# Decoder block, last stage: the gate product as seven half-size products, and the norm factor of p applied ahead of its product

## The diff under test

- The 32 tiles become 16 units (rp, hf): two feature tiles by two runs of 512 tokens. Each makes seven products of 8 matmuls in place of eight, with sums and differences of weight blocks (`gate_sums`, in place and in `eG`) and of operand blocks (`gate_operands`, in place in the loaded operand and in three more blocks of 8 KB).
- The units run (0,0), (1,0), (0,1), (1,1), then both halves of each further rp. Unit i uses four banks for its products; its projections use the four banks of the unit before.
- ScalarE copies three partial products out of PSUM, GpSimd adds two of them and applies the rstd of h to half of the gates, VectorE does the rest of the combination.
- p is multiplied by its rstd in the output-projection stage and stored in bfloat16 (`pnbuf`); `r3` falls away.
- `h3` is added to and stored in place; the `o3` buffers fall away.
- The loads of the second token half no longer wait for the last store of `vbuf`, each waits for its own chunks.

```diff
+            for i, (rp, hf) in enumerate(units):                     # TensorE
+                V11, V6, V7, V22, V1, V2, V5 = uG[hf]
+                W, E, slot = wp[rp % 3], eG[rp % 2], wpp[rp % 3]
+                P, Q, X, Y = [4 * (i % 2) + c for c in range(4)]
+                PR, QR, XR, YR = [4 - 4 * (i % 2) + c for c in range(4)]
...
+                w.wait_ge(s_gsum, 2 * rp + 2)
+                w.wait_ge(s_guc, 4 * hf + 4)
+                settle(P)
+                product(P, lambda k: W[:, k, 128:256], V11, True, False)
+                settle(Q)
+                product(Q, lambda k: W[:, 8 + k, 0:128], V22, True, False)
+                w.wait_ge(d_pn, 32)
+                proj(PR, 2, 1)
+                proj(QR, 1, 2)
+                w.wait_ge(s_gsnap, 3 * i + 1)
+                product(P, lambda k: W[:, 8 + k, 128:256], V5, False, True)
+                w.wait_ge(s_gsnap, 3 * i + 2)
+                product(Q, lambda k: W[:, k, 0:128], V2, False, True)
                 if i == 0:
                     w.wait_ge(s_eaccv, 2)
                     v_sums(1, 6)
+                settle(X)
+                product(X, lambda k: E[2][:, k, :], V1, True, False)
+                settle(Y)
+                product(Y, lambda k: E[0][:, k, :], V6, True, True)
+                proj(YR, 3, 3)
+                proj(XR, 0, 4)
+                w.wait_ge(s_gsnap, 3 * i + 3)
+                product(X, lambda k: E[1][:, k, :], V7, False, True)
...
+            def gate_operands(hf, part):                             # VectorE
+                w.wait_ge(d_v[2 * hf + part], 64)
+                a11, a21, a12, a22, V1, V2, V5 = [v[:, 4 * part:4 * part + 4, :] for v in uG[hf]]
+                dve.tensor_tensor(out=V1, in0=a11, in1=a22, op=ALU.add)
+                dve.tensor_tensor(out=V2, in0=a21, in1=a22, op=ALU.add)
+                dve.tensor_tensor(out=V5, in0=a11, in1=a12, op=ALU.add).then_inc(s_guc, 1)
+                w.wait_ge(s_guc, 4 * hf + 2 * part + 1)
+                dve.tensor_tensor(out=a21, in0=a21, in1=a11, op=ALU.subtract)
+                dve.tensor_tensor(out=a12, in0=a12, in1=a22, op=ALU.subtract).then_inc(s_guc, 1)
...
+                    if hf == 1 and n == 14:
+                        gate_sums(0)
+                    if hf == 1 and n in (12, 13):
+                        gate_operands(0, n - 12)
...
+            for i, (rp, hf) in enumerate(units):
...
+                if i > 0:
+                    finish_11(i - 1)
+                    times(i - 1, 2, 3, 3, 3)
+                    times(i - 1, 1, 2, 0, 4)
+                nxt = 1 if i == 0 else rp + 1 if i >= 3 and i == last_unit[rp] and rp < 7 else None
+                if nxt is not None:
+                    gate_sums(nxt)
+                w.wait_ge(s_gp, 7 * i + 3)
+                w.wait_ge(s_g34, 2 * i + 1)
+                dve.tensor_tensor(out=s4, in0=s3, in1=P, op=ALU.subtract).then_inc(s_gd, 1)
...
+                gated(i, 3, 2)
+                w.wait_ge(s_gp, 7 * i + 4)
+                gated(i, 4, 1)
+                if i < 2:
+                    gate_operands(1, i)
+                times(i, 3, 0, 2, 1)
+                times(i, 4, 1, 1, 2)
...
             w.wait_ge(s_dn, 64)
-            for gk in range(4):
+            for gk in (0, 2, 1, 3):
                 load_v(1, gk)
```

More of the change, by code:

```diff
@@ L486, in build_nc @@
         acc2 = at(200, [128, HT], F32)
[L488 to L492, removed]
+        pT32 = at(120, [128, 2, S], F32)
+        pTn = at(156, [128, 2, S], BF16)
+        uG = [[at(o + 8 * i, [128, 8, 512], BF16) for i in range(7)] for o in (0, 100)]
+        uGv = [at(o, [128, 32, 512], BF16).rearrange("p (a b) c -> p a b c", a=4, b=8) for o in (0, 100)]
+        wp = [at(o, [128, 16, 256], BF16) for o in (156, 56, 172)]
+        eG = [[at(o, [128, 8, 128], BF16) for o in oo] for oo in ((168, 170, 97), (91, 93, 95))]
+        wpp = [at(88 + i, [128, 2, 256], BF16) for i in range(3)]
+        pTb = at(64, [128, 2, S], BF16)
         r2 = [at(164, [128, HT], F32), acc2]
[L494 to L497, removed]
+        h3 = [at(72 + 4 * i, [128, HT], F32) for i in range(4)]
+        gt = [[at(o, [128, 512], F32) for o in oo] for oo in ((184, 186, 188, 190, 198), (180, 182, 192, 194, 196))]
         maskb = cb[:, 0:128]
@@ L511, in O_of @@
             return psall[:, b0 * 512:(b0 + 2) * 512].rearrange("p (a b) -> p a b", a=4, b=256), b0
-        order = [(nb * 4 + n2, hf) for nb in range(4) for hf in (0, 1) for n2 in range(4)]
+        units = [(0, 0), (1, 0), (0, 1), (1, 1)] + [(rp, hf) for rp in range(2, 8) for hf in range(2)]
+        last_unit = {rp: max(i for i, u in enumerate(units) if u[0] == rp) for rp in range(8)}
         H1C = [6, 5, 5]
@@ L851, in tensor @@
                             mm.then_inc(s_wdh, 1)
[L852 to L889, removed]
@@ new lines, in tensor, with product, proj @@
+            for i, (rp, hf) in enumerate(units):
[3 more added lines that the diff above has]
+                PR, QR, XR, YR = [4 - 4 * (i % 2) + c for c in range(4)]
+                def product(bank, lhs, u, first, done):
+                    for k in range(8):
+                        mm = pe.matmul(ps[bank], lhsT=lhs(k), rhs=u[:, k, :], start=first and k == 0, stop=done and k == 7,
+                                       skip_group_check=True)
+                    mm.then_inc(s_gp, 1)
+                def proj(bank, c, reader):
+                    settle(bank)
+                    for kc in range(2):
+                        t0 = hf * HT + c % 2 * 512
+                        mm = pe.matmul(ps[bank], lhsT=slot[:, kc, c // 2 * 128:c // 2 * 128 + 128], rhs=pTb[:, kc, t0:t0 + 512],
+                                       start=kc == 0, stop=kc == 1)
+                    mm.then_inc(s_pp, 1)
+                    free[bank] = (s_tm, 4 * i + reader)
+                w.wait_ge(s_gsum, 2 * rp + 2)
[11 more added lines that the diff above has]
+                product(Q, lambda k: W[:, k, 0:128], V2, False, True)
@@ L1063, in scalar, with snap, sigmoid @@
                         act.activation(out=sqE, in_=h1[n % 3], func=AF.Square).then_inc(s_esq, 1)
-            for v in range(64):
-                if v == 2:
-                    v_rstd(1, 6)
-                w.wait_ge(s_sgs, v + 1)
-                act.activation(out=sg[v % 4], in_=sg[v % 4], func=AF.Sigmoid).then_inc(s_sig, 1)
+            def snap(i, k, idx):
+                w.wait_ge(s_gp, 7 * i + idx)
+                act.activation(out=gt[i % 2][k], in_=ps[4 * (i % 2) + (0, 1, 2)[k]], func=AF.Copy).then_inc(s_gsnap, 1)
+            def sigmoid(i, k):
+                act.activation(out=gt[i % 2][k], in_=gt[i % 2][k], func=AF.Sigmoid).then_inc(s_sig, 1)
+            for i in range(16):
+                if i > 0:
+                    w.wait_ge(s_gr, 2 * i - 1)
+                    sigmoid(i - 1, 2)
+                if i < 2:
+                    for q in ((1, 2), (0,))[i]:
+                        w.wait_ge(d_h1s[q], 32 * H1C[q])
+                    for q in range(2 * i):
+                        w.wait_ge(d_us[q], 256)
+                    w.wait_ge(s_dn, 64)
+                    w.wait_ge(s_eaccv, 2 * i)
+                else:
+                    w.wait_ge(s_out, 4 * (i - 2) + 4)
+                snap(i, 0, 1)
+                if i > 0:
+                    w.wait_ge(s_gr, 2 * i)
+                    sigmoid(i - 1, 1)
+                snap(i, 1, 2)
+                for v, k in ((1, 3), (2, 4)):
+                    w.wait_ge(s_gg, 2 * i + v)
+                    sigmoid(i, k)
+                if i == 0:
+                    v_rstd(1, 6)
+                snap(i, 2, 5)
+            w.wait_ge(s_gr, 31)
+            sigmoid(15, 2)
+            w.wait_ge(s_gd, 65)
+            sigmoid(15, 1)
         def vector(dve):
@@ L1245, in vector @@
                                           op=ALU.add).then_inc(s_h, 1)
+                    if oi in (6, 7, 8, 9):
+                        t0 = (oi - 6) * 512
+                        w.wait_ge(d_pt, 16)
+                        w.wait_ge(s_rs, oi - 5)
+                        for kc in range(2):
+                            dve.tensor_tensor(out=pTn[:, kc, t0:t0 + 512], in0=pT32[:, kc, t0:t0 + 512], in1=rstd3[:, t0:t0 + 512],
+                                              op=ALU.mult).then_inc(s_pn, 1)
                     if n == 15:
@@ new lines, in gated, with times @@
+            def gated(i, k, c):
+                hf, bank = units[i][1], 4 * (i % 2) + (0, 1)[k - 3]
+                t = c % 2
+                w.wait_ge(s_rs, hf * 2 + t + 9)
+                dve.tensor_tensor(out=gt[i % 2][k], in0=ps[bank], in1=r2[hf][:, t * 512:t * 512 + 512], op=ALU.mult).then_inc(s_gg, 1)
+            def times(i, k, bank, c, v):
+                n = 2 * units[i][0] + c // 2
+                w.wait_ge(s_sig, 4 * i + v)
+                w.wait_ge(s_pp, 4 * i + v)
```

(137 more changed lines are left out.)

84 lines of the change are left out of this document (35 added, 49 removed).

## The program it belongs to

```python
h = h + concat(A, B) @ w_out                                  # attention
u2 = rms_norm(h, g_ffn)
h = h + (silu(u2 @ w_gate) * (u2 @ w_up)) @ w_down            # channel mixer
gate = sigmoid(rms_norm(h, g_ple) @ w_ple_gate)               # 2048 x 2048 weights
h = h + gate * rms_norm(p @ w_ple_proj, g_ple_out)            # p: 2048 x 256
```

## Baseline

| what | value |
|---|---|
| device time, median of 3 (lowest to highest) | 3154.28 us (3152.99 to 3154.81) |
| profiled execution: span of the slowest core (all cores) | 3159.5 us (3145.7 to 3159.5) |
| granted TensorE clock, median of each die | 0.997 and 0.997 |
| busy share of the span: PE, VectorE, ScalarE, GpSimd | 96%, 49%, 34%, 21% |
| first matmul of the last stage | 2901.18 us |
| between 2901 and 3143 us (242 us): PE, VectorE, ScalarE, GpSimd busy | 242.0, 124.9, 46.1, 79.2 us |
| VectorE, one pass of 512 float32 read from PSUM in this stage | 0.69 us (scalar_tensor_tensor 0.75) |
| GpSimd, one pass of 512 float32: here; in the seven-product blocks | 1.27; 1.26 and 1.47 us |
| ScalarE, one sigmoid of 512 | 0.63 us |
| issue of the last `vbuf` and `hbuf` stores, until | 2904.7 us |
| issue of the four `vbuf` loads for the second token half | 2910.54 us |
| from 2960 us on: `outT` stores and `hbuf` loads, median to landing | 3.0 and 5.5 us |

### Profiler output for the unedited kernel

The page is one execution under the profiler, slowest core; times in us unless marked ns, Lnnn a source line. Parts: engine busy times, 40 slices in busy tenths (PEclk is TensorE's granted clock), DMA queues, the critical chain, the costliest instruction groups (busy, mean ns, idle before and its releaser), DMA issues.

```text
span 3159.5 us, 49100 instructions; the slowest of 8 cores (3145.7 to 3159.5 us)
## 1 busy us (share of the span) xinstructions
PE 3048.4 (96%) x17100; PEld 1519.2 (48%) x17100; DVE 1542.4 (49%) x2432; ACT 1067.3 (34%) x1906; POOL 673.0 (21%) x603
## 2 busy tenths in 40 slices
PE   5889899999999999999999999999999999999998
PEld 2446566666564444444444444444444444444444
DVE  6677655555562115765666222256665650001555
ACT  4576666666674221122222111122222221112111
POOL 4412200000001330122222111122222221111333
PEclk9999999999999999999999999999999999999999
DMA  8331211120444888554544688754545457987753
GB/s 219 87 53 40 46 24 34 22 35 7 72 110 132 193 200 172 99 93 81 94 82 88 152 177 188 164 95 83 94 82 92 84 100 168 191 174 171 219 165 109
DMA packets 90783, 354.62 MB, mean 112 GB/s; under 512 B 9424, under 2 KB 17872, under 8 KB 74544
## 3 DMA queue, kind: packets, MB, share of 16 engines
q0 software_dynamic: 28768, 177.68, 34.8%
q1 hardware_dynamic: 61776, 173.81, 17.7%
HBM read 459.92 MB, written 68.68 MB: 167 GB/s over the span
## 4 chain that ended last, share of the span: by engine, by line
PE 86%; DVE 5%; DMA 3%; issue 3%; ACT 2%; POOL 0%; DVEq 0%; ACTq 0%; SPq 0%; POOLq 0%
PE psall L793 31%; PE psall L845 18%; PE psall L606 8%; PE psall L741 7%; PE psall L861 7%; PE psall L691 4%; PE psall L672 3%; PE psall L626 3%; DMA arena<-hbuf 1%; DMA arena<-xT 1%; DVE arena L1116 1%; PE psall L872 1%; DVE arena L1163 1%; DMA arena<-w_down 1%; PE psall L637 1%
## 5 line engine op out<-in xcount | busy, mean ns | idle before, releaser
L793 PE MATMUL psall<-arena 128*128 128x512 bf16 x4592 | 993.5, 379 | 7.5 <-DVE arena L1268 7.0
L793 PEld LDWEIGHTS psall<-arena 128*128 128x128 bf16 x4592 | 449.6, 98 | 551.3 <-issue 11.0
L845 PE MATMUL psall<-arena 128*128 128x512 bf16 x2816 | 610.1, 380 | 4.2 <-DMA arena<-w_down 4.2
L606 PE MATMUL psall<-arena 128*128 128x512 bf16 x1600 | 478.1, 382 | 10.7 <-DVE arena L1116 9.8
L845 PEld LDWEIGHTS psall<-arena 128*128 128x128 bf16 x2816 | 275.9, 98 | 338.3 <-issue 7.4
L1006 ACT ACTIVATE arena<-psall 128x512 f32<-128x512 f32 x246 | 146.8, 597 | 670.2 <-PE psall L793 666.6
L961 ACT ACTIVATE arena<-psall 128x512 bf16<-128x512 f32 (+3 forms) x640 | 318.7, 533 | 144.7 <-PE psall L672 75.9
L1359 DVE TENSOR_TENSOR arena<-psall,arena 128x512 f32<-128x512 f32 x64 | 41.2, 686 | 510.2 <-PE psall L845 510.2
L691 PE MATMUL psall<-arena 128*128 128x129 bf16 x2176 | 226.0, 220 | 7.0 <-DVE arena L1188 6.1
L672 PE MATMUL psall<-arena 128*128 128x512 bf16 (+3 forms) x640 | 221.2, 347 | 6.9 <-ACT arena L961 4.5
L861 PE MATMUL psall<-arena 128*128 128x512 bf16 x1024 | 226.2, 379 | 0.0
(11 more groups left out here) (164 smaller groups left out, 3276.3 us busy)
## 6 DMA issues: line engine op xcount, KB each, us to landing
arena<-hbuf SPq DMA_DIRECT2D x96, 512.0 KB, 9.6
arena<-w_gate POOLq DMA_DIRECT2D x44, 1024.0 KB, 9.7
arena<-w_up POOLq DMA_DIRECT2D x44, 1024.0 KB, 9.7
arena<-w_down POOLq DMA_DIRECT2D x64, 704.0 KB, 8.5
hbuf<-arena SPq DMA_DIRECT2D x64, 512.0 KB, 8.2
arena<-w_in POOLq DMA_DIRECT2D x17, 1024.0 KB, 10.7
arena<-xT SPq DMA_DIRECT2D x16, 1024.0 KB, 7.6
arena<-xT SPq DMA_DIRECT2D x32, 512.0 KB, 6.3
```

The lines of the kernel that those rows point to most:

```text
L606: mm = pe.matmul(ps[b], lhsT=wB[wi % 3][:, k, c0:c0 + 128], rhs=uT[:, k, tc * 512:tc * 512 + 512], start=k == 0, stop=k == 15)
L793: mm = pe.matmul(ps[bank], lhsT=weights[:, k0 + k, c0:c0 + 128], rhs=u[:, k, :], start=first and k == 0, stop=done and k == 7, skip_group_ ...
L845: mm = pe.matmul(ps[bb[t]], lhsT=wd[q % 3][:, f % 22, :], rhs=aT[:, f, t * 512:t * 512 + 512], start=f == 0, stop=f == NF - 1)
```

## Expected

The prediction took TensorE's back-to-back matmuls to bound the last stage: 3154.3 us less 27.6 of gate matmuls, plus 12 for the start and 1 for the tail, gives 3139.7, forecast as 3140 us, range 3127 to 3153.

## On the chip

The kernel now needs 0.7% more time.

The changed kernel is slower: its time is 1.007 of the kernel before, interval 1.0053 to 1.0087. It took 3176.24 and 3179.29 us in two of its four executions, beside 3154.55 us (median) of the kernel before; in the other two, one die of the chip showed a lower clock, and such executions are left out of every time and ratio here.

The account below looks back on a forecast made before the run.

Parts of the forecast that it names:

- 27.6 us less matmul time: Last stage: seven products instead of eight leave 896 of 1024 gate matmuls, 27.6 us less, all on TensorE's path.
- No gaps from the third unit on: Later units: VectorE's about 7 us plus 4 us every second unit, GpSimd's 10 to 11, fit beside TensorE's 13.8 us.
- The start costs 12 us: First units: second-half operand sums make the second unit 6 to 9 us late, the third 3 to 5; 12 us lost.
- The chain that the prediction names: Second unit's start: loads out at 2904.7 us land at 2915.4; passes and multiplies follow, banks come at 2923 to 2925.5.
- The second pair's tile hides in the same wait: Stage start: the second pair's weight tile, 16.3 us under way, lands before the second unit gets its banks.
- 1 us of tail: End of the last stage: a longer tail takes 1 us off the saving.
- The strongest way to a slower time, 16 us for every unit and 3175 us in all: Every unit: ScalarE, GpSimd, VectorE handover sets about 16 us instead of 13.8, 3175 us; slower by over 0.2%: chance 0.11.

## Review

### Why the prediction was wrong

The prediction gave 3140 us (3127 to 3153) and measured was a slowdown to 1.007 of the time before, 3176 to 3179 us.

**The main cause.** The saving is there, but the new sums stand in VectorE's list ahead of the passes that let TensorE go on, and there they wait for loads and for GpSimd: with the later weight sums, the second token half's operand sums and its loads taken away, the last stage fell by 28.3 us (274.1 to 245.8 us, both with two issues turned as told below). For the kernel as it is the account of that stage is: 258.3 us before, less 27.6 us of matmuls, is 230.7; measured were 277.4, so 46.7 us were added. (A unit is two feature tiles by two runs of 512 tokens, 13.8 us of matmuls; the first has 15.5. All numbers are medians of eight cores.) In the changed kernel's own trace these are

- 16.4 us of wait ahead of the first unit,
- 13.5 us in the first three units, which took 22.7, 18.8 and 15.1 us,
- 12.2 us in the twelve units behind them, which took 15.6 us with weight sums and 14.1 without,
- 4.4 us of a longer tail (12.3 us from the last matmul to the end instead of 8.0), and 0.4 us in the last unit.

What they come from, the variants tell. Turning the order of two issues, so that a 128 KB block no longer goes behind a tile of 1 MB, took the stage from 277.4 to 274.1 us, 3.3 us less. From there

- 12.4 us are the weight sums of the later pairs (274.1 to 261.7 us when they ran on 8 of 128 columns),
- 10.2 us the loads of the second token half (274.1 to 263.9 us without them),
- 6.2 us the passes of the second half's operand sums (274.1 to 267.9 us on 16 of 512 columns),
- 4.4 us the longer tail, the same in all variants,
- about 10 us what is left. With weight sums, operand sums and loads all taken away this is 6.6 us of waits, ahead of the first unit and in it, and 4.1 us of matmuls at TensorE's lower clock behind those waits.

With those three taken away together, the kernel took 0.9967 (0.9954 to 0.9980) of the time before, and units from the third on took 13.8 us. That shows that the seven products and the rounds through ScalarE and GpSimd by themselves are not what makes the kernel slow.

Point by point:

- *27.6 us less matmul time:* right. With the weight sums of the later pairs on 8 of 128 columns two units of the steady part took 27.62 us (gate matmuls starting at 2976.95 and 3004.57 us). Before, the same work was four tiles of 7.77 us, 31.1 us; eight times the difference is 27.6 us.
- *No gaps from the third unit on:* this step failed, by 12 us. The prediction added up VectorE's and GpSimd's busy time per unit, saw that it fits into 13.8 us, and left out the order: sums, then gated passes, then sigmoids, then the copy for which TensorE's last product waits. TensorE waited 1.6 us there in each unit with sums. The size was off as well: 4 us were forecast for a set of sums, and a set took 6.3 us (2976.32 to 2982.63) where GpSimd worked beside it, 3.3 us (2910.70 to 2914.00) where it did not.
- *The start costs 12 us:* this step failed too; it cost 30 us. The sum has no term for a wait ahead of the first unit, and that wait was 16.4 us: VectorE's first weight sums stand there for the 128 KB block, behind them stands the eviction of the last down tile, and what waits for that eviction, the last stores and the loads behind them, moved back as well. Counted from the end of the last down product, the loads went out after 21.3 us instead of 3.5 and were there after 33.5 us instead of 14.2 (slowest core). The chain that the prediction names (loads land, five passes, two multiplies, banks free) is the one that the timeline shows, and seen from the start of the first unit it came out as forecast: the second unit 7.2 us late (6 to 9 forecast), the third 5.0 us (3 to 5). That is luck in part. With the order of the two issues turned, the loads went out 10 us earlier but took 22.5 us to land instead of the 10.7 that the prediction assumed, and the second unit was 16.6 us late.
- *The second pair's tile hides in the same wait:* right for the changed kernel, though in another wait: the sums of the second pair came so late that they never waited for their tile, and the first unit lost 0.3 to 0.8 us. With the 128 KB block issued ahead of the 1 MB tile, the tile shows: VectorE waited 4.6 us for it, and 4.2 us of wait in the first unit followed.
- *1 us of tail:* 4.4 us. The span ends when GpSimd's closing drain ends, not with the last store. GpSimd's last pass ended 0.6 us after the last matmul before and 4.5 us after it now, because it scales a gate and adds the last tile behind the last products; its drain ended 7.1 and 7.6 us after that pass, on all eight cores alike. The rows (timeline, and all instructions of one line: duration in ns, start in us), before and after:

```profile
3150.91 1.26 POOL L1571 TENSOR_TENSOR arena<-arena 128x512 f32<-128x512 f32 x1 [2.23 <-DVE arena L1387]
L395 POOLq DRAIN  x1: 8397/8397/8397, 3150.9 to 3150.9; - x1
3167.08 1.26 POOL L1668 TENSOR_TENSOR arena<-arena 128x512 f32<-128x512 f32 x1 [1.79 <-DVE arena L1453]
L394 POOLq DRAIN  x1: 8887/8887/8887, 3167.1 to 3167.1; - x1
```

- *The strongest way to a slower time, 16 us for every unit and 3175 us in all:* the number came close by luck, the reason did not hold. Units of the steady part took 14.8 us on average, and more than half of the loss lies in the start.

The wait in front of the stage, 18.2 us on the slowest core, is the largest line of the waits and misleads: turning the order of two issues cut it from 16.4 to 4.3 us in the median and brought 3.3 us, since the next unit waited for loads that landed no earlier.

### What to carry to other kernels

When a stage is bound by one engine, busy time that fits beside it is not enough: follow the helper engines' lists in order, and ask of every new pass which release it now stands in front of, and for which transfer it will stand still. Sums that save matmuls need their operands earlier than the matmuls did; put them where their data is long there, not in the first unit that reaches them (no run here tried it). Ask of every wait whether what it counts is what the pass reads: the first sums here read a tile that had been there for some 200 us, and waited for a block that they do not read, because both count on one semaphore. A large wait in a profile is worth only what the next wait behind it leaves.

### What the runs showed of the hardware that was not expected

VectorE passes with both operands in SBUF and GpSimd passes held each other up. With the weight sums of the later pairs on 8 of 128 columns, a pass of 128x64 takes 0.18 us by itself, and took 1.30 us where it started together with a GpSimd addition (start us, duration us, engine, line, operation, operands, count, idle time before and what ended it):

```profile
2978.32 2.48 POOL L1669 TENSOR_TENSOR arena<-arena 128x512 f32<-128x512 f32 x2
2978.32 1.30 DVE L1354 TENSOR_TENSOR arena<-arena 128x64 bf16<-128x64 bf16 x1
2980.77 0.18 DVE L1357 TENSOR_TENSOR arena<-arena 128x64 bf16<-128x64 bf16 x1
```

1.30 us is about the length of one GpSimd pass (1.26 us): this VectorE pass began with it and ended with it. Not every pass was held: others of 128x64 that began together with a GpSimd pass took 0.18 us. In the full sums of the changed kernel both sides show it, a VectorE pass with 1.75 us in place of 0.68 and GpSimd passes with 1.7 in place of 1.26:

```profile
2976.36 1.77 POOL L1676 TENSOR_TENSOR arena<-arena 128x512 f32<-128x512 f32 x1 [1.59 <-ACT arena L1077]
2978.09 3.39 POOL L1668 TENSOR_TENSOR arena<-arena 128x512 f32<-128x512 f32 x2
2978.60 1.75 DVE L1353 TENSOR_TENSOR arena<-arena 128x1024 bf16<-128x1024 bf16 x1
```

That explains why a set of full sums took 6.3 us in place of 3.3. The Trainium skill, page "SBUF — State Buffer", section "Who interferes with whom", says that contention on the port pair which VectorE and GpSimd share is an exclusive lock, and that a VectorE instruction with two SBUF inputs contends with a GpSimd instruction that reads SBUF; the trace agrees, with 1.30 beside 0.18 us and 1.75 beside 0.68. So eight passes of GpSimd in a unit are not beside VectorE's way.

TensorE's clock falls in the waits at the start (stretches of the changed kernel: from and to, length, busy us of PE, PEld, DVE, ACT and POOL, then the granted clock as a share of full speed, the DMA share and GB/s):

```profile
2896.00:2914.00 18.00, 0.21 (x1) 0.00 (x0) 3.20 (x6) 0.00 (x0) 1.07 (x2) 0.59 1.00 223
2914.00:2937.00 23.00, 18.55 (x66) 7.41 (x68) 14.67 (x17) 9.83 (x13) 3.20 (x2) 0.87 0.78 224
```

After the 18.2 us wait the first weight loads, one for each matmul, start 0.43 us apart, twice 0.216: TensorE runs at 1.2 GHz before it comes back to 2.4.

```profile
2914.77 0.15 PEld L863 LDWEIGHTS psall<-arena 128*128 128x128 bf16 x1 [0.27 <-issue]
2915.20 0.15 PEld L863 LDWEIGHTS psall<-arena 128*128 128x128 bf16 x1 [0.28 <-issue]
```

The Trainium skill, page "TensorE: Matmul & The Clock Gate", section "What's actually happening", tells of these two levels by how busy the engine has been; the trace agrees with 0.59 granted in the wait and 0.87 in the stretch behind it. So a wait costs more than its length: weight loads that start about 0.43 us apart came to 3.0 to 6.1 us over 0.216 in the stage, by core, and to 0.2 us before the change.

The first of the two stretches above also has the DMA share: 1.00 for 18 us at 223 GB/s. With the 128 KB block issued ahead of the 1 MB tile, the issue of the eight `vbuf` loads took SP's queue 20.75 us: it stood in its own issues while the DMA share was 1.03 (from 2908 to 2928 us, at 244 GB/s). In the changed kernel they took 10.53 us, at a share of 0.78.
